# New places for every engine's steps and new PSUM banks outside the delta rule in a hybrid decoder layer

## What was changed

All four engines' tables have new places, some 500 numbers; TensorE's table has new banks too. The period stays 296.2. Some steps have explicit waits that they had through the order before. Buffers, tiles, instructions and operands are as they were. The table is cut here to entries around which the text turns (the minus and plus lines name the same steps); the code of the waits is whole.

```diff
 "PE": """
-... q.0@4=-267.52 q.1@5=-265.52 q.2@2=-263.76 q.3@6=-262.01 k@7=-260.25 v.0@0=-258.52 cvP.0@1=-257.59 v.1@4=-255.86 z.0@3=-213.55 z.1@0=-211.85
-at.2.0@0=-198.48 at.2.1@1=-197 cvN.2@1=-185.18 cvN.3@1=-183.93 cvN.4@4=-178.97 cvN.5@5=-178.72 cvN.6@1=-178.48 cvN.7@4=-177.38 at.2.7@7=-164.76
-at.3.4@6=-164.51 at.3.6@3=-162.17 at.3.7@1=-160.27 dn.0.0.0=-158.34 dn.1.0.0=-158.03 md.0@43=53.56 md.7@01=71.98 wo.0@2=89.71 wo.1@4=93.57
-wo.2@2=99.53 wo.3@2=113.78 pnT.0@4=136.17 up.0.0@6=144.58 up.16.1@4=215.93 up.18.1@4=224.75 up.21.1@4=238.33 dw.0.0@7=240.14 dw.0.1=242.63
-y2.0@4=299.85 ...
+... q.0@3=-272.113644 q.1@7=-267.880021 q.2@4=-266.512644 q.3@7=-260.309108 k@6=-269.377105 v.0@5=-263.965422 cvP.0@1=-262.533224 v.1@0=-248.833565
+z.0@6=-216.686024 z.1@7=-213.641697 at.2.0@4=-199.330502 at.2.1@6=-194.876616 cvN.2@4=-187.206823 cvN.3@6=-187.096771 cvN.4@7=-185.907636
+cvN.5@5=-181.98497 cvN.6@0=-179.730227 cvN.7@4=-177.946219 at.2.7@3=-171.181061 at.3.4@4=-169.813052 at.3.6@1=-165.971915 at.3.7@4=-160.616234
+dn.0.0.0=-160.483852 dn.1.0.0=-165.832033 md.0@47=52.260166 md.7@10=76.814256 wo.0@2=87.607666 wo.1@4=88.787917 wo.2@2=91.782572 wo.3@1=113.629242
+pnT.0@7=137.931578 up.0.0@4=145.93923 up.16.1@0=213.469572 up.18.1@0=223.945974 up.21.1@2=240.970653 dw.0.0@6=241.246461 dw.0.1=246.67015
+y2.0@4=299.599742 ...
 "ACT": """
-... g=-248.22 at.1.7=-176.49 pw.0=94.65 pw.1=97.22 pw.2=106.7 pw.3=120.38 pnA.2=117.05 pnB.2=122.74 pnA.3=133.98 ...
+... g=-223.610672 at.1.7=-170.846217 pw.0=96.344164 pw.1=98.723882 pw.2=101.873278 pw.3=117.78627 pnA.2=117.164977 pnB.2=130.59879 pnA.3=132.863951 ...
 "DVE": """
-... cvN.7=-176.97 ss=-175.95 at.2.6=-165.54 den.3=-164.81 at.3.4=-163.82 at.3.6=-161.06 y.pw.0=98.15 y.pw.1=105.69 y.pw.2=112.4 y.pw.3=129.29
-pnA.3=135.87 y.p2.3=317.49 ...
+... cvN.7=-174.770377 ss=-141.064053 at.2.6=-166.383828 den.3=-163.966963 at.3.4=-163.888462 at.3.6=-163.623125 y.pw.0=91.689161 y.pw.1=101.606826
+y.pw.2=107.469494 y.pw.3=132.232862 pnA.3=134.901333 y.p2.3=313.302693 ...
 "POOL": """
-... cvS.5=-184.77 cvS.6=-183.07 cvS.7=-178.57 ss=-176.23 pnA.1=112.52 pnA.2=119.33 po.pw.2=114.25 pr.pw.3=123.7 po.pw.3=130.73 hal=-161.08
-dn.3.17.0=12.76 dn.3.21.0=27.85 po.p2.1=310.23 po.p2.2=316.03 po.p2.3=318.91 ...
+... cvS.5=-186.748358 cvS.6=-173.709133 cvS.7=-173.588062 ss=-168.555132 pnA.1=123.616635 pnA.2=126.536896 po.pw.2=110.212925 pr.pw.3=130.217079
+po.pw.3=133.409902 hal=-106.269165 dn.3.17.0=27.506101 dn.3.21.0=34.830763 po.p2.1=323.366444 po.p2.2=339.593446 po.p2.3=343.404821 ...
```

```diff
@@
                 proj(p, v3(slot(t, "kvg"), 8, 264), 0, t, 0).then_inc(*P_k.up("k"))
 
             def v_(t, i2):
+                w.wait_ge(*unit_in(t, "kvg"))
+                w.wait_ge(*A_ux.at("u", 4 * t + 3))
+                w.wait_ge(*V_ux.at("u", 4 * t + 3))
                 wk = v3(slot(t, "kvg"), 8, 264)
                 p = take(BANK["v", t, i2], A_v.at("t", 2 * t + i2), V_v.at("d", 2 * t + i2))
                 for b in (2 * i2, 2 * i2 + 1):
@@
 
             def z(t, b):
                 w.wait_ge(*unit_in(t, "z"))
+                w.wait_ge(*A_ux.at("u", 4 * t + 3))
+                w.wait_ge(*V_ux.at("u", 4 * t + 3))
                 p = take(BANK["z", t, b], A_z.at("z", t * 4 + b))
                 wz = v3(slot(t, "z"), 8, 512)
                 for kc in range(KC):
@@
                     return take(2 * j + DN_PAR[name], *freed)
 
                 if ph == 0:
-                    if b == 0:
-                        w.wait_ge(*A_cs.at("s", t * 12 + 11))
-                        w.wait_ge(*V_g.at("g", t))
+                    w.wait_ge(*A_cs.at("s", t * 12 + 11))
+                    w.wait_ge(*V_g.at("g", t))
                     p = bank("gc", VD.at("gc", n))
                     mm(out=p[:, 0:4], lhsT=Umat, rhs=gcol[:, b, :], start=True, stop=True).then_inc(*PD.up("gc"))
                     p = bank("k", AD.at("k", n)).bitcast(BF16)
@@
                         i.then_inc(*PD.up(f"u{l}"))
                 elif ph == 17:
                     p = bank("kS", VD.at("R", n))
+                    w.wait_ge(*GN.at("kd", n))
                     w.wait_ge(*GN.at("qd", n))
                     if first_of(t) and b == 0:
                         w.wait_ge(*G_zd.at("sb", t // NT))
@@
                 if k2 % 2 == 0:
                     s = t // NT
                     w.wait_ge(*P_xt.at("t", 8 * t + 4 * hf + k2))
+                    if t >= 2:
+                        w.wait_ge(*P_up.at("v", (t - 1) * NPAIR - 1))
                     w.wait_ge(*V_set.at("wc"))
                     for e in range(2):
                         kc = 2 * k2 + e
@@
 
             def q(t, c):
                 w.wait_ge(*P_q.at("q", 4 * t + c))
+                if t:
+                    w.wait_ge(*P_sc.at("s", SC_NO["at", t - 1, NB - 1, 3]))
+                    w.wait_ge(*P_ma.at("b", 8 * t - 1))
                 fn(out=qT[:, c, :], in_=ps[BANK["q", t, c]], func=AF.Copy, scale=-0.125).then_inc(*A_q.up("q"))
 
             def k_(t):
@@
                 elif c == 0 and t:
                     for j in range(2):
                         w.wait_ge(*G_dn[j].at("yz", ((t - 1) * NB + 2 + j) // 2))
+                        w.wait_ge(*V_dn[j].at("st", ((t - 1) * NB + 2 + j) // 2))
+                elif c == 0:
+                    w.wait_ge(*V_set.at("mk"))
                 p = ps[BANK["cvP", t, c]]
                 fn(out=cvp[(c // 2) % 3][:, c % 2, :], in_=p, func=AF.Copy, scale=vc(V_DNC, 36 + c))
                 fn(out=hdn[:, c, :], in_=p[:, T - 3:T], func=AF.Copy).then_inc(*A_cv.up("c"))
 
             def cvS(t, c):
                 w.wait_ge(*V_cv.at("h", t * 6 + c // 2))
+                if c == 8 and t:
+                    w.wait_ge(*P_md.at("b", 8 * t - 1))
                 fn(out=dqk[:, c, :] if c < 8 else dvT[:, c - 8, :], in_=cvp[(c // 2) % 3][:, c % 2, :], func=AF.Silu).then_inc(*A_cs.up("s"))
 
             def z(t, b):
@@
             def ma(t, c):
                 n = t * 8 + c
                 w.wait_ge(*P_ma.at("g", n))
+                if c == 0 and t:
+                    w.wait_ge(*P_dw.at("b", 8 * t - 1))
                 if c >= 2:
                     w.wait_ge(*V_ma.at("m", n - 2))
                 fn(out=sg[c % 2], in_=ps[BANK["ma", t, c][0]], func=AF.Tanh, scale=0.5).then_inc(*A_ma.up("s"))
@@
                 if k2 % 2:
                     s = t // NT
                     w.wait_ge(*P_xt.at("t", 8 * t + 4 * hf + k2))
+                    if t >= 2:
+                        w.wait_ge(*P_up.at("v", (t - 1) * NPAIR - 1))
                     w.wait_ge(*V_set.at("wc"))
                     for e in range(2):
                         kc = 2 * k2 + e
@@
                 if t:
                     for j in range(2):
                         k = ((t - 1) * NB + 2 + j) // 2
+                        w.wait_ge(*A_dn[j].at("sbf", k))
                         w.wait_ge(*A_dn[j].at("yt", k))
                         w.wait_ge(*V_dn[j].at("y1", k))
                 pool.memset(ap=Sst, constant=0.0).then_inc(*G_zd.up("s"))
@@
                     u = nxt[0]
                     n = UNITS[u][1]
                     if u >= NSLOT:
+                        if UNITS[u - NSLOT][1] == "kvg":
+                            w.wait_ge(*P_k.at("k", UNITS[u - NSLOT][0]))
                         w.wait_ge(*unit_done(u - NSLOT))
                     w.wait_ge(d_cast[cast_of[n]], cast_n[cast_of[n]])
                     sp.dma_start(out=wring[u % NSLOT][:, 0:unit_len[n]], in_=wsc[n]).then_inc(d_w[u % NSLOT], 16)
```

More of the change, by code:

```diff
@@ L279 @@
[L279 to L286, removed]
@@ new lines @@
+xT.1.3@7=-309.025547 q.0@3=-272.113644 k@6=-269.377105 q.1@7=-267.880021 q.2@4=-266.512644 v.0@5=-263.965422 cvP.0@1=-262.533224 q.3@7=-260.309108
+cvP.1@2=-253.13969 v.1@0=-248.833565 cvP.2@4=-248.58954 cvP.3@5=-248.04037 cvP.4@3=-247.6241 cvP.5@6=-247.110427 cvP.6@2=-245.426114
+cvP.7@0=-243.838865 at.0.0@5=-231.510895 at.0.1@1=-226.639292 cvP.8@4=-222.382644 cvP.9@7=-221.95762 z.0@6=-216.686024 cvP.10@3=-216.300529
+at.0.4@5=-215.469103 cvP.11@2=-214.526599 at.0.2@4=-214.39867 z.1@7=-213.641697 z.2@1=-209.448258 at.0.3@5=-209.082927 z.3@6=-209.074045
@@ new lines @@
+at.1.0@0=-208.115442 at.0.5@1=-206.492198 at.1.1@0=-206.345646 at.1.2@6=-206.024628 at.1.3@7=-205.576394 cvN.0@7=-201.669015 at.0.6@1=-200.985258
+at.2.0@4=-199.330502 cvN.1@7=-197.792875 at.2.1@6=-194.876616 at.0.7@1=-192.0845 at.2.2@7=-191.134927 at.1.4@5=-190.033437 at.1.5@1=-188.04911
+cvN.2@4=-187.206823 cvN.3@6=-187.096771 at.2.3@0=-186.628008 at.3.0@3=-186.285964 at.1.6@5=-186.243448 cvN.4@7=-185.907636 cvN.5@5=-181.98497
+cvN.6@0=-179.730227 cvN.7@4=-177.946219 at.2.4@0=-175.004048 at.2.5@7=-174.75053 at.3.1@6=-173.795968 at.3.2@4=-173.019081 at.2.6@0=-172.946259
@@ new lines @@
+dn.0.12.0=-111.783334 dn.1.11.0=-110.817248 dn.1.12.0=-109.863487 dn.0.13.0=-109.440151 dn.0.14.0=-106.828014 dn.0.15.0=-102.811238
```

(83 more changed lines are left out.)

101 lines of the change are left out of this document (26 added, 75 removed).

## The program it belongs to

```python
def layer(h, c, w):
    sh1, sc1, g1, sh2, sc2, g2 = split(silu(c) @ ada_w + ada_b)
    u = rms_norm(h, norm_mix_pre) * (1 + sc1) + sh1
    q, k, v, dqkv, dz, dbeta, da, gate_a, gate_d = split(u @ w_in)
    y_attn = sliding_window_gqa(q, k, v, sinks, rel_bias)       # window 128, 8 heads, 2 kv heads
    qkv = silu(causal_depthwise_conv(dqkv, conv_w))             # width 4; q and k L2-normed
    y_dn = rms_norm(chunk_gated_delta_rule(...)) * silu(dz)     # 4 heads of 128
    merged = sigmoid(gate_a) * (y_attn @ w_a) + sigmoid(gate_d) * (y_dn @ w_d)
    h = h + g1 * rms_norm(merged @ w_out, norm_mix_post)
    u = rms_norm(h, norm_ffn_pre) * (1 + sc2) + sh2
    gate, val = split(causal_depthwise_conv(u @ w_up, ffn_conv_w))   # width 3, 2 x 2816
    return h + g2 * rms_norm((gelu(gate) * val) @ w_down, norm_ffn_post)
```

## Where the time went without the edit

| | us |
|---|---|
| median of 3 runs | 2677.26 |
| lowest and highest | 2664.63, 2679.25 |
| profiled execution, its own time | 2671.79 |
| profiled execution, span of the slowest core (4) | 2670.3 |
| spans of all cores | 2656.6 to 2670.3 |

### Profiler output for the unedited kernel

How to read it: one execution, slowest core, us unless ns; L and a number is a source line. 1 busy time by engine, 2 the same in 40 slices (tenths; PEclk the granted TensorE clock), 3 DMA queues, 4 the chain that set the end, 5 groups by cost and what they waited for, 6 DMA issues and landing times.

```text
span 2670.3 us, 48218 instructions; the slowest of 8 cores (2656.6 to 2670.3 us)
## 1 busy us (share of the span) xinstructions
PE 2257.8 (85%) x14161; PEld 1252.4 (47%) x14394; DVE 1575.1 (59%) x3070; ACT 1449.3 (54%) x3175; POOL 1273.3 (48%) x1225
## 2 busy tenths in 40 slices
PE   3555678899979998899979998899979997999697
PEld 1234434555445554555445554555445553545343
DVE  1254436774668556775568556775568466764271
ACT  1252336673567546774567456674567446653371
POOL 2234425673257524673267424673267424672372
PEclk7767789899989999899979999899979999899899
DMA  9999999734513353225513353224513363224242
GB/s 134 161 152 155 156 172 183 136 108 145 206 48 138 116 190 125 76 98 171 197 48 132 107 192 125 83 97 159 200 48 132 106 206 111 80 98 148 95 140 90
DMA packets 133095, 351.28 MB, mean 132 GB/s; under 512 B 17731, under 2 KB 84460, under 8 KB 114412
## 3 DMA queue, kind: packets, MB, share of 16 engines
q1 hardware_dynamic: 56908, 304.13, 33.9%
q0 software_dynamic: 75936, 44.06, 15.8%
...
## 4 chain that ended last, share of the span: by engine, by line
PE 70%; DVE 9%; issue 8%; POOL 5%; ACT 4%; DMA 2%; another core or an unknown queue 2%; DVEq 0%; POOLq 0%; ACTq 0%; SPq 0%
PE ps L919 32%; PE ps L1172 10%; PE ps L1148 5%; PE ps L1135 2%; PE ps L959 2%; PE ps L1121 2%; DMA rH<-ada_w 2%; PE ps L901 1%; PE ps L909 1%; PE ps L1071 1%; PE ps L1057 1%; DVE rF L1751 1%; PE ps L1067 1%; PE ps L1033 1%
## 5 line engine op out<-in xcount | busy, mean ns | idle before, releaser
L919 PE MATMUL ps<-uT,wr 128*128 128x512 bf16 x4771 | 1116.3, 382 | 45.6 <-DVE rF L1751 14.2
L919 PEld LDWEIGHTS ps<-uT,wr 128*128 128x128 bf16 x4928 | 472.9, 98 | 565.4 <-issue 58.2
L1172 PE MATMUL ps<-rH,wr 128*128 128x512 bf16 x1363 | 315.6, 381 | 24.4 <-POOL rH L1956 21.8
L1964 POOL TENSOR_TENSOR rF<-rF 128x511 f32<-128x511 f32 x176 | 223.4, 1269 | 159.0 <-DVE rF L1754 143.5
L1956 POOL TENSOR_TENSOR rH<-rF 128x512 bf16<-128x512 f32 x176 | 223.3, 1271 | 53.9 <-ACT rF L1428 38.6
L1576 DVE SCALAR_TENSOR_TENSOR rN<-ps,vec,rN 128x509 f32<-128x509 f32 (+2 forms) x288 | 212.7, 747 | 60.8 <-ACT hdn L1295 39.5
L1172 PEld LDWEIGHTS ps<-rH,wr 128*128 128x128 bf16 x1408 | 135.1, 98 | 173.8 <-issue 27.4
L1867 POOL TENSOR_TENSOR rN<-dqk 128x512 bf16<-128x512 bf16 x64 | 65.7, 1038 | 273.4 <-ACT dqk L1299 211.9
L1950 POOL TENSOR_TENSOR xh<-xh,rH 128x1024 f32<-128x1024 f32 x64 | 150.4, 2352 | 49.2 <-DVE rH L1738 48.4
L1361 ACT ACTIVATE rN<-ps 128x512 bf16<-128x512 f32 x160 | 95.5, 602 | 140.9 <-PE ps L1067 140.9
L1943 POOL TENSOR_TENSOR por<-por,half 128x1 f32<-128x1 f32 x64 | 35.2, 554 | 282.3 <-DVE por L1729 282.3
...
## 6 DMA issues: line engine op xcount, KB each, us to landing
...
```

The lines of the kernel that those rows point to most:

```text
L919: i = mm(out=p, lhsT=wu[:, kc, c0:c0 + 128], rhs=uT[t % 2][:, kc, :], start=kc == 0, stop=kc == KC - 1)
L1172: i = mm(out=p, lhsT=wd[:, f, (oc % 2) * 128:(oc % 2) * 128 + 128], rhs=hidT[:, fc, :], start=fc == 0, stop=fc == NPAIR - 1)
L1964: tt(out=acc, in0=acc, in1=fft[pr % 2][:, 1:T], op=ALU.add).then_inc(*G_up.up("v"))
```

## Expected

TensorE was taken to bound the kernel. From 2677 us, 20 us gained at the mixer's end over 8 tiles and 3 us lost to perturbed orders gave 2660; the prediction was 2659 us, between 2618 and 2700.

## Timing with the edit

Run time went down by 3.6%.

| | before | after |
|---|---|---|
| median of 4 runs, us | 2677.09 | 2574.61 |
| ratio of after to before | | 0.9639, 95% interval 0.9596 to 0.9682 |
| profiled execution, span of the slowest core | 2670.3 | 2571.7 |
| TensorE busy on that core, us | 2257.8 (85%) | 2253.5 (88%) |

A forecast was written before the change was run, and what follows sets the result against it.

The forecast's parts named there:

- TensorE bounds the kernel: Whole kernel: TensorE is the limit, busy for 39.79 of 40 us between 1260 and 1300 us.
- between the holes there is little to win: Outside the mixer's end: new places can win nothing in the window where TensorE is busy for 39.79 of 40 us.
- a loss of 3 us: Delta rule and up projection: perturbed orders, with banks 0 to 3 now shared between them, cost 3 us in all.
- The hole stays: End of each tile's mixer, last output projection to first up-projection transpose, 19.7 us: remains, as GpSimd's powers stay ahead of rstd.
- the change takes 2.5 us a tile out of it: Mixer's end: about 1.1 us at the sum of squares and 1.5 us for the rest; 20 us in 8 tiles.
- The shared banks hold the up projection up: Slower side: up projections wait in shared banks behind the delta rule's norm; part of 3 us a tile lost, about 2698 us.
- The third output projection close behind the second starves the stretch before the fourth: Slower side: only small matmuls remain until wo.3; part of 3 us a tile lost, about 2698 us; slower by over 0.5%: 0.24.
- The added waits cost next to nothing: Explicit waits added to some steps: claimed to cost next to nothing, with no us counted for them.

## Afterwards

### Why the prediction was wrong

The kernel took 2574.61 us (ratio 0.9639, interval 0.9596 to 0.9682); forecast were 2659 us and a range of 2618 to 2700. The main cause: the new order takes 12.5 of 24.5 us of TensorE's idle out of every tile, 8.1 in the mixer (from the merging to the first transpose for the up projection) and 4.4 around the up and down projections, and 2.9 us of its busy time with it, so that a tile takes 283.6 us in place of 299.0. That the idle is two gains and not one was shown by running the halves: the mixer's places alone took its idle from 17.2 to 9.5 us a tile (ratio 0.9879), the other places alone took theirs from 7.3 to 3.2 (ratio 0.9897).

**TensorE bounds the kernel, and between the holes there is little to win.** The first half held: TensorE is busy for 85% of the span before and 88% after. The second failed. It was read from one 40 us window with 0.2 us of idle, and about half of the miss of 84 us lies here: the places outside the mixer alone shortened the six full tiles by 47 us. These stages held 7.3 us of idle a tile, in small waits: 3.0 around the down projection's start, 3.3 in the up projection. The table of waits had the row (TensorE for GpSimd's last product of the up projection, 21.8 us in 8 times). With the second half of the first down projection moved back right behind its first half, and nothing else, the full tiles of the kernel after took 13 us more (2592.65 us, 18 more in all): two transposes of the next tile's x and a step of the delta rule had filled that wait. The forecast gave this side a loss of 3 us.

**The hole stays, and the change takes 2.5 us a tile out of it.** It stayed: GpSimd's powers still stand ahead of the last block's rstd. But from the first block's output projection to the first transpose it shrank from 47.3 to 40.5 us, with 8.6 us less of idle; so the term, 2.5 us, was measured as 6.8. (It was also taken eight times, and the hole comes seven times: in the last tile the transpose follows 0.1 us behind the projection.) The forecast expected 20 us from three moves: the fifth sum of squares (cvN.4) ahead of the last output projection on TensorE, the square of that projection's result ahead of a transpose's eviction on ScalarE, an attention scaling ahead of the norm's last product on VectorE. Those three alone in the kernel before gave 2666.49 us, 0.2%. So the step that failed here is the attribution: the moves named were real, yet behind each stood the next step that was blocked. VectorE's queue stood for 4.96 us at the sixth sum of squares, which TensorE makes behind the last output projection, with an attention scaling and a norm's statistics behind it, and the powers began 2.9 us after that projection's end in place of 2.6. In the kernel after both of these stand ahead of that sum in VectorE's order, they are done before the projection ends, and the powers begin 1.2 us after it; then the norm of the last block meets no attention step either. From the end of the last output projection to the first transpose it takes 14.1 us in place of 18.0. Ahead of that projection the forecast saw only a way to lose; there another 2.9 us a tile were gained.

The Trainium skill, "PSUM — Partial Sum Buffer", section "Engine vs sequencer instructions", says that the queues of ScalarE, VectorE and GpSimd are strict first-in first-out. The traces agree: VectorE had two ready steps behind the sum that it waited 4.96 us for.

**The shared banks hold the up projection up.** They didn't. With the old banks in the new places the kernel takes 2586.41 us, 12 us more than after, and the up projection takes 91.2 us in place of 90.9; the new banks gain, and they do so between the start of the last output projection and the first transpose (21.3 to 19.3 us).

**The third output projection close behind the second starves the stretch before the fourth.** That was the way to the slower side. The stretch from the first to the fourth fell from 24.1 to 21.2 us instead: TensorE waited only 0.4 us a tile ahead of the third, and the norm's product on its result starts 8.6 to 9.9 us ahead of the fourth's end, before 6.2 to 7.1.

**The added waits cost next to nothing.** They weren't run alone. The kernel with the three moves, which has all of them, is 0.2% faster than before, and its stages away from the moves have the lengths of before (the up projection 93.5 and 93.9 us, from the last down projection to the merging 56.7 both), so no cost of theirs shows.

A loss that the forecast didn't have: the first tile's transpose comes 13 us later (medians 470, 483). GpSimd stood 26 us ahead of the issue of a weight's write, and a chain over VectorE made TensorE wait 29 us behind it. The places outside the mixer alone lose 26 us there and lead to the same wait (31 us). That the order of these steps makes the wait is read from the trace and wasn't tested.

Open is what makes up the part that neither half gives, 1.4%: some 14 us in the six full tiles, 10 at the start, 5 in the remainder. The first projections and the delta rule's first steps were old in both halves. The start varies too, so a few us there settle nothing: the kernel after and the one without its filler have the same order up to the first transpose and reached it at 488 and 497 us on their slowest cores (medians 483, 488).
